# Experts' loop: low part of the down weights on VectorE, weight splits in two halves per block, h gathered at the beginning of a block

**Profiler page.** The page is one execution under the profiler, slowest core; times in us unless marked ns, Lnnn a source line. Parts: engine busy times, 40 slices in busy tenths (PEclk is TensorE's granted clock), DMA queues, the critical chain, the costliest instruction groups (busy, mean ns, idle before and its releaser), DMA issues. The chain is left out here.

```text
span 2504.6 us, 48951 instructions
## 1 busy us (share of the span) xinstructions
PE 2161.2 (86%) x13933; PEld 1875.6 (75%) x13934; DVE 1506.6 (60%) x2670; ACT 1283.1 (51%) x2447; POOL 956.6 (38%) x824
## 2 busy tenths in 40 slices
PE   3999999999999983999999925999989899998880
PEld 3999898999898982888888814778777777776760
DVE  5666656677776565676776753565556545645551
ACT  5555555555555562555555503565546545645441
POOL 2000000000000001343343416888877877877763
PEclk9999999999999996999999966999999999999995
DMA  4111011111101016443444407787898898789862
GB/s 156 35 34 33 33 33 45 47 33 34 41 33 33 33 41 176 147 147 143 149 145 143 150 27 222 190 219 194 216 296 215 236 272 226 189 236 270 246 130 74
DMA packets 249925, 333.44 MB, mean 133 GB/s; under 512 B 76561, under 2 KB 193297, under 8 KB 249810
## 3 DMA queue, kind: packets, MB, share of 16 engines
q1 hardware_dynamic: 194354, 219.31, 26.5%
q0 software_dynamic: 55472, 113.21, 19.2%
HBM read 262.24 MB, written 147.21 MB: 163 GB/s over the span
## 5 line engine op out<-in xcount | busy, mean ns | idle before, releaser
L110 PE MATMUL proj<-u_hi,w_lo 128*128 128x256 f32 x1792 | 524.3, 293 | 57.3 <-ACTq L425 28.3
L111 PE MATMUL proj<-u_lo,w_hi 128*128 128x256 f32 x1792 | 507.2, 283 | 0.0
L112 PE MATMUL proj<-u_hi,w_hi 128*128 128x256 f32 x1792 | 507.1, 283 | 0.0
L110 PEld LDWEIGHTS proj<-u_hi,w_lo 128*128 128x128 f32 x1792 | 343.5, 192 | 77.8 <-issue 53.2
L825 POOL MEMSET unused<- 128x660 int32 x1 | 0.6, 648 | 946.9 <-POOLq L118 946.9
L111 PEld LDWEIGHTS proj<-u_lo,w_hi 128*128 128x128 f32 x1792 | 343.8, 192 | 1.2
L112 PEld LDWEIGHTS proj<-u_hi,w_hi 128*128 128x128 f32 x1792 | 343.6, 192 | 0.0
L110 PE MATMUL gu<-gu_hi,x_lo 128*128 (+1 forms) x680 | 279.5, 411 | 9.4 <-DVE gu_lo L1725 6.9
L112 PE MATMUL gu<-gu_hi,x_hi 128*128 (+1 forms) x680 | 270.9, 398 | 0.0
L111 PE MATMUL gu<-gu_lo,x_hi 128*128 (+1 forms) x680 | 270.2, 397 | 0.0
L1507 POOL DMA_INDIRECT h_rows<-ys,slot x87 | 186.6, 2145 | 41.2 <-issue 23.6
(11 more groups left out here) (333 smaller groups left out, 5129.0 us busy)
## 6 DMA issues: line engine op xcount, KB each, us to landing
gu_raw<-in_w_gate SPq DMA_DIRECT2D x32, 1024.0 KB
gu_raw<-in_w_up SPq DMA_DIRECT2D x32, 1024.0 KB
dn_raw<-in_w_down SPq DMA_DIRECT2D x32, 1024.0 KB
xt<-in_x SPq DMA_DIRECT2D x34, 512.0 KB, 4.6
mt<-mixT SPq DMA_DIRECT2D x34, 512.0 KB, 4.3
x_tile<-in_x SPq DMA_DIRECT2D x34, 512.0 KB, 5.0
h_rows<-h_tile SPq DMA_DIRECT2D x32, 512.0 KB, 4.3
u_rows<-u_tile SPq DMA_DIRECT2D x32, 512.0 KB, 2.6
```

The costliest lines, as they stand in the source:

```text
L110: pe.matmul(out, w_lo, x_hi, start=first, stop=False)
L111: pe.matmul(out, w_hi, x_lo, start=False, stop=False)
L112: return pe.matmul(out, w_hi, x_hi, start=False, stop=last)
```

**Starting point.**

| what | value |
|---|---|
| time, median of 3 (lowest to highest) | 2506.51 us (2505.06 to 2508.39) |
| the profiled execution | 2506.32 us |
| its span | 2504.6 us |
| TensorE matmul busy | 2161.2 us (86%) |
| VectorE busy | 1506.6 us (60%) |
| ScalarE busy | 1283.1 us (51%) |
| GpSimd busy | 956.6 us (38%) |
| experts' stage | about 1500 to 2505 us of the span |
| granted clock in it, by hundreds of us from 1600 to 2400 | 0.97 to 1.00 |
| busy in its stretch 1700 to 1800 us | TensorE 95.97, VectorE 53.23, ScalarE 55.30, GpSimd 81.50 us |

**Computes.**

```python
def hierarchical_moe(xt, w_group_router, w_expert_router, w_gate, w_up, w_down):
    ...
    row_tok = jnp.zeros((P,), jnp.int32).at[dest].set(t_s)
    row_w = jnp.zeros((P,), f32).at[dest].set(w_s)
    ...
    xb = xt[row_tok].reshape(n_blocks, MOE_BLOCK, D)

    def expert_block(args):
        xblk, e = args
        hid = jax.nn.silu(xblk @ w_gate[e]) * (xblk @ w_up[e])
        return hid @ w_down[e]

    yb = lax.map(expert_block, (xb, block_exp))
    y = yb.reshape(P, D) * row_w[:, None].astype(xt.dtype)
    return jnp.zeros_like(xt).at[row_tok].add(y)

def reference(...):
    ...
        u2 = rms_norm(h, norm2_g[l])
        y = hierarchical_moe(u2.reshape(B * S, D), ...)
        h = h + y.reshape(B, S, D)
    return rms_norm(h, final_g)
```

**Change tried.** The subtraction that gives the low part of the down weights moves from GpSimd to VectorE. Splits of the gate and up weights (four pieces) are made two pieces before and two behind the hidden rows' part of the block, on ScalarE and VectorE, and TensorE waits for them half by half. On GpSimd the gather of h comes right behind the gather of xg, with its waits (its index, the store that last read its buffer, the adds), ahead of the root and of the add. It therefore waits for one add less, and the plan counts a tile as finished one block later.

```diff
-ADDS_OPEN = 1
+ADDS_OPEN = 2
...
@@ GpSimd @@
-            split_dn_lo(0, 0)
...
                     for b in range(U):
                         idx_in[(b + RING) % U].wait(pool, g, (b + RING) // U)
                         turned.wait(pool, g, b - 1)
                         gather((b + RING) % U, b % RING)
                         last = (b - 2) % RING
+                        rows_in[b].wait(pool, g, 1)
+                        out_stored[b % RING].wait(pool, g, b // RING)
+                        y_added.wait(pool, g, b - 1)
+                        gather_h(b, b % RING)
                         root(hss[:, last:last + 1], 1, h_squared, b, eps_added, rooted, g, b)
                         for n in range(2):
                             y_taken[n].wait(pool, g, b)
                         y_added.wait(pool, g, b)
                         add_y((b - 1) % U)
-                        rows_in[b].wait(pool, g, 1)
-                        out_stored[b % RING].wait(pool, g, b // RING)
-                        gather_h(b, b % RING)
-                        split = planned(pool, g * U + b, SPLIT, 1)
-                        with pool.If(split):
-                            run = planned(pool, g * U + b, RUN, E - 1)
-                            split_dn_lo(run + 1, pool.snap((run + 1) % 2, min_val=0, max_val=1))
                         h_scaled.wait(pool, g, b + 1)
                         store_out((b - 2) % U, last)
@@ TensorE @@
-                        pe.wait_ge(gu_lo_done.sem, nrun * GU_PARTS + GU_PARTS)
+                        pe.wait_ge(gu_lo_done.sem, nrun * GU_PARTS + GU_PARTS // 2)
                         x_lo_done.wait(pe, g, b)
                         gate_up(b + 1, nbuf, 0)
...
                         turn(g, b + 2)
+                        pe.wait_ge(gu_lo_done.sem, nrun * GU_PARTS + GU_PARTS)
                         gated.by(gate_up(b + 1, nbuf, KD // 2))
@@ ScalarE @@
                         with a.If(split):
-                            split_gu_hi(g, b)
+                            split_gu_hi(await_raw(g, b), range(GU_PARTS // 2))
                         h_turned.wait(a, g, b + 1)
                         h_hi_done.by(a.activation(h_hi[:], hp[:], ACT.Copy))
                         turned.wait(a, g, b + 1)
                         take_x(b)
                         with a.If(split):
                             run = planned(a, g * U + b, RUN, E - 1)
-                            split_dn_hi(a.snap((run + 1) % 2, min_val=0, max_val=1))
+                            buf = a.snap((run + 1) % 2, min_val=0, max_val=1)
+                            split_gu_hi(buf, range(GU_PARTS // 2, GU_PARTS))
+                            split_dn_hi(buf)
                         square_h(g, b)
@@ VectorE @@
+            def split_dn_lo(run, buf):
+                for c in range(DN_PARTS):
+                    v.wait_ge(dn_hi_done.sem, run * DN_PARTS + (c + 1))
+                    v.tensor_tensor(part(dn_lo, buf, c, 1), part(dn_raw, buf, c, 1),
+                                    part(dn_hi, buf, c, 1).bitcast(F32), ALU.subtract
+                                    ).then_inc(dn_lo_done.sem, 1)
...
                         with v.If(split):
                             run = planned(v, g * U + b, RUN, E - 1)
-                            split_gu_lo(run + 1, v.snap((run + 1) % 2, min_val=0, max_val=1))
+                            split_gu_lo(run + 1, v.snap((run + 1) % 2, min_val=0, max_val=1), range(GU_PARTS // 2))
                         h_hi_done.wait(v, g, b + 1)
                         h_lo_done.by(v.tensor_tensor(h_lo[:], hp[:], h_hi[:].bitcast(F32), ALU.subtract))
                         take_x(g, b + 2)
+                        with v.If(split):
+                            run = planned(v, g * U + b, RUN, E - 1)
+                            buf = v.snap((run + 1) % 2, min_val=0, max_val=1)
+                            split_gu_lo(run + 1, buf, range(GU_PARTS // 2, GU_PARTS))
+                            split_dn_lo(run + 1, buf)
                         last = (b - 2) % RING
                         normalize(hb[last][:], hss[:, last:last + 1], rooted, b + 1, h_scaled, g)
```

More of the change, by code:

```diff
@@ L1514, in root @@
                 done.by(pool.tensor_tensor(total, total, power[:, 0:width], ALU.pow))
[L1516 to L1522, removed]
             for b in range(RING):
@@ L1640, in take_x, with await_raw @@
                 x_hi_done.by(a.activation(x_hi[:, b % 2], tps[:], ACT.Copy))
-            def split_gu_hi(g, b):
+            def await_raw(g, b):
                 if b is None:
@@ L1657, in split_gu_hi @@
                         y_taken[1].wait(a, g, 0)
-                for n in range(GU_PARTS):
+                return buf
+            def split_gu_hi(buf, parts):
+                for n in parts:
                     a.activation(part(gu_hi, buf, n * KS, KS), part(gu_raw, buf, n * KS, KS), ACT.Copy
@@ L1679, in _ @@
                 take_x(b)
-            split_gu_hi(0, None)
+            split_gu_hi(await_raw(0, None), range(GU_PARTS))
             split_dn_hi(0)
@@ L1720, in take_x, with split_gu_lo @@
                 x_lo_done.by(v.tensor_tensor(x_lo[:, b % 2], tps[:], x_hi[:, b % 2].bitcast(F32), ALU.subtract))
-            def split_gu_lo(run, buf):
-                for n in range(GU_PARTS):
+            def split_gu_lo(run, buf, parts):
+                for n in parts:
                     v.wait_ge(gu_hi_done.sem, run * GU_PARTS + (n + 1))
@@ L1744, in _ @@
                 take_x(0, b)
-            split_gu_lo(0, 0)
+            split_gu_lo(0, 0, range(GU_PARTS))
+            split_dn_lo(0, 0)
             v.sem_inc(y_taken[1].sem, 1)
```

**Outcome.** The edit cost 4.9% of the run time.

The changed kernel takes 2628.68 us, the median of 4 runs (2627.83 to 2629.28); the kernel before took 2505.78 us on the same chips. The ratio is 1.049 with an interval of 1.0472 to 1.0508: 123 us slower, where 26 us less was forecast.

What follows compares the result with a forecast made beforehand. GpSimd was taken to pace the experts' loop, above TensorE's floor of 9.66 us a block. Landing 5.3 plus about 5 us gave about 10.35 us a block, 0.32 us x 84 = 27 us less: 2480 us, 2430 to 2526 (8 in 10).

Steps and rivals of the forecast that it cites:

- GpSimd paces the loop: Experts' loop: GpSimd's mean block is close to the loop's 10.67 us, and TensorE's largest wait needs GpSimd's low part.
- TensorE has about 85 us of room: Experts' loop: TensorE's floor is 9.66 us of a 10.67 us block, about 1.0 us x 84 blocks.
- the move takes 1.87 us a block off GpSimd: Experts' loop: 2 x 2.44 us leave GpSimd in each of 29 of 75 blocks, 140 us in 800.
- VectorE has room: Experts' loop: VectorE, busy 53 of 100 us, can take the subtraction, though blocks with a split get long on it.
- the early gather gives time back: GpSimd's block: only the gather of xg still hides the store's landing; about 5 us of other work follows in series.
- 5.3 us pass from the store's start until the gather of h can go: GpSimd's block start: the store's landing taken as 5.3 us, from 4.4 to 6.1 us read in the profile.
- The sum: GpSimd's block: landing 5.3 us plus about 5 us in series, about 10.35 us in every block; 27 us less in all.
- The strongest way to the other side: Store right behind the add lands after 6 us: 11 us a block, about 2534 us; slower by over 0.2% got 0.26.

**Why the prediction was wrong.**

The main cause of the measured outcome: at the beginning of a block GpSimd now waits for the store that it issued last, at the end of the block before, and that store lands late, as it is issued right behind the add. GpSimd stands idle 4.6 us a block before the gather of h, 339 us in 900, against 0.7 us before. With the gather put back behind the add, and all else of the change kept, the kernel took 2470.9 us in place of 2628.7. With the gather left early but its buffer stored a block sooner (a tile of h then lives a block less), it took 2494.4 us. With the early gather alone, added to the kernel before, it took 2686.2 us.

- **That GpSimd paces the loop** and TensorE has about 85 us of room: right as far as the runs show. Before, GpSimd was busy 8.5 us of a block of 10.67 us and idle 2.2 us, most of it gaps of issue. Without the early gather the rest of the change gained 37 us, though it takes 1.87 us a block off GpSimd; how much of the 37 us comes from the move and how much from the splits in halves was not taken apart.
- **That the move takes 1.87 us a block off GpSimd and that VectorE has room**: right for the outcome. GpSimd's busy time fell from 8.5 to 6.5 us a block, and a piece of the subtraction takes 1.22 us on VectorE in place of 2.44. Its room was not free, though: with the gather put back, GpSimd's store waits 130 us in 800 for VectorE to normalize, behind the splits.
- **That the early gather gives time back, since landing and about 5 us of GpSimd's work then stand in series**: right. The serial part measured 5.1 us: gather 1.07, root with its add 0.8, add of y 2.44, gaps 0.8.
- **That 5.3 us pass from the store's start until the gather of h can go, the landing: this is the term that failed.** From the store's start to the gather it is 1.11 (store) + 0.31 (gap) + 1.04 (gather of xg) + 4.58 (idle) = 7.0 us. The landing itself takes 6.1 of them, and 0.9 us more pass between the landing and the gather's start, for which the sum had no term. The 5.3 us stood on two landings, 6.07 and 4.39 us, out of a chain that lists others of up to 8.1 us. By the times of the semaphores the mean of 74 stores of the kernel before was 4.8 us: 3.9 where no weights were coming in, 6.4 where they were. So 5.3 us was not too small for the order of work it was read in. But the change puts the store right behind the add in every block, and there it lands after 5.6 us without weights coming in and 6.9 us with them. With the early gather alone, added to the kernel before, both orders are in one run: where no weights came in, the store landed after 5.7 us right behind the add, and after 2.6 us with the subtraction in between.
- **The sum**: 6.1 + 0.9 + 5.1 = 12.1 us a block in place of 10.35. The error of about 1.8 us times 84 is 150 us, and turns the forecast gain of 26 us into the loss of 123 us.
- **The strongest way to the other side** was the same mechanism: a store behind the add that lands after 6 us, 11 us a block, 2534 us. Its landing was right; the 0.9 us between landing and gather was missing there too, and it was given too little weight.

Nor is the loss one of VectorE waiting for the root, though that is the largest wait in the profile of the changed kernel, 307 us in 900. With the root put ahead of the gather this wait fell to 62 us, and the kernel still took 2573.8 us.

**What to carry to other kernels.**

In a ring of buffers, look for the instruction that frees the buffer and how long before the reuse it is issued: moving a gather from behind the other work to ahead of it raised its wait from 0.7 to 4.6 us a block, since the store that frees the buffer was the last thing issued. A landing time read from a trace belongs to the order of work and to the traffic that it was read in: take the mean over many blocks, not two of them, and if the change brings another DMA of the same queue close ahead, count from that DMA, and add what passes between the landing and the start of what waits for it (0.9 us here). If such an order is wanted, shorten the life of what is in the buffer, and see that no other engine now waits for the landing instead (ScalarE stood 259 us in 800 when it squared the tile too soon).

**What was unexpected of the hardware.**

VectorE and GpSimd hold each other up. In the kernel before, the normalizing on VectorE takes 1.28 us when it is alone. Beside a subtraction one of the two takes longer. Two places, each in order of time:

```profile
1611.72 5.71 POOL L1520 TENSOR_TENSOR dn_lo<-dn_raw,dn_hi  x2 [1.71 <-ACT dn_hi L1664]
1612.74 2.46 DVE L1737 SCALAR_TENSOR_TENSOR hb<-hb,hss,fg 128x1024 f32<-128x1024 f32 x1
...
1806.23 6.24 DVE L1737 SCALAR_TENSOR_TENSOR hb<-hb,hss,fg 128x1024 f32<-128x1024 f32 x1
1806.60 4.78 POOL L1520 TENSOR_TENSOR dn_lo<-dn_raw,dn_hi  x2
1812.40 0.41 DVE L1753 TENSOR_TENSOR hid<-act_g,gu 128x256 f32<-128x256 f32 x1
```

In the second place, and in four others like it, it took 6.2 us: it began 0.4 us ahead of GpSimd's two subtractions and ended 1.1 us behind the second, and the hidden rows stood behind it. In the first it began during a subtraction, ended 1.1 us behind that one, and the two subtractions took 5.71 us in place of 4.78. It looks as if the two engines took turns here, which is read from seven such places and not tested by a run. In 1600 to 2400 us 66 normalizings without a subtraction beside them took 1.28 us each and the 8 others 4.67 us on average, which makes the mean of 1643 ns; it was 1284 ns once the subtraction had left GpSimd. With the early gather alone, where GpSimd still subtracts, no normalizing fell beside a subtraction in the same stretch, and they took 1.28 us; the subtractions took 2934 ns on average there in place of 2438, for a reason that no run shows. The Trainium skill, page "GPSIMD Engine Reference", section "1. Specifications", says that GpSimd's SBUF interfaces are shared with VectorE, with contention against instructions that have two SBUF inputs. The normalizing has two, and the trace agrees. The move of this work from GpSimd to VectorE took it out of the way, though it did not make VectorE idler: its busy time went from 6.2 to 6.8 us a block.
